# Handing the last sum and post-norm of every stage to the next one, in a four-layer hybrid decoder trunk on eight cores

### Which function is being tuned?

```python
def rms_norm(x, g):
    xf = x.astype(jnp.float32)
    y = xf * lax.rsqrt(jnp.mean(xf * xf, axis=-1, keepdims=True) + RMS_EPS)
    return (y * g.astype(jnp.float32)).astype(x.dtype)

def short_conv_mixer(x, w_in, w_dw, w_out):
    gate_b, gate_c, h = jnp.split(x @ w_in, 3, axis=-1)
    return (gate_b * causal_depthwise_conv(gate_c * h, w_dw)) @ w_out

def conv_ffn(x, w_up, w_dw, w_down):
    h = causal_depthwise_conv(x @ w_up, w_dw)
    g, u = jnp.split(h, 2, axis=-1)
    return (jax.nn.silu(g) * u) @ w_down

    for i in range(DEPTH):                       # x (8, 2048, 1024), D_FF 2816
        h = rms_norm(x, norm_g[i, 0])
        ...                                      # h = mixer i mod 3 of h
        x = x + rms_norm(h, norm_g[i, 1])
        h = conv_ffn(rms_norm(x, norm_g[i, 2]), ffn_w_up[i], ffn_w_dw[i], ffn_w_down[i])
        x = x + rms_norm(h, norm_g[i, 3])
```

### Which lines change?

- The last sum and the post-norm of the last tile of a projection or a down phase are returned as a pair of functions. The next stage runs the sum behind the matmuls of its first unit, and the Ln, the Exp and the 16 VectorE operations behind the evictions of that unit.
- Inside a projection the end of tile t comes behind the first unit's matmuls of tile t+1; sums of successive tiles use different PSUM banks. The factor of the last tile is written to SB16 instead of scratch slots 10 and 11.
- The convolution and pooling mixers take the squares of tiles 2 and 3 into six buffers, two or three after each unit, and their sums after the next unit. The convolution starts with tiles 0 and 1 of its first three weight blocks, then tiles 2 and 3 of these, and its scratch is triple-buffered.
- Attention in layer 0 runs four units of tile 0 with the sums of tile 1 in the second of them; in layer 3 the hand-over and the sums of tiles 2 and 3 are placed between units.
- The first weight block is requested without waiting for a part of X; the second now waits for it. All loads of X's second token tile are issued by SyncE.

```diff
-                  reads={0: [("X", 0, 512)], 2: [("X", 7 * S + 1536, 7 * S + 2048)]}.get(j, []),
+                  reads={1: [("X", 0, 512)], 2: [("X", 7 * S + 1536, 7 * S + 2048)]}.get(j, []),
...
-                    P.op("act" if t < 2 and c % 4 >= 2 else "sp",
+                    P.op("act" if t < 1 and c % 4 >= 2 else "sp",
...
+            RS9 = (SBf32[:, 2048:2560], ("SB16", 4096, 5120))
...
+            def prenorm_parts(l, j, t, sqt, rs_dst):
...
+                def sq(c):
+                    o = c * S + 512 * t
+                    sq_ap, sq_rg = sb16(sqt[c % len(sqt)])
+                    P.op("act", I("activation", out=sq_ap, in_=X[:, o:o + 512], func=AF.Square),
+                         reads=[("X", o, o + 512)], writes=[sq_rg])
+
+                def stat(c):
+                    sq_ap, sq_rg = sb16(sqt[c % len(sqt)])
+                    P.op("pe", I("matmul", SS[:, :], lhsT=ONES[:, :], rhs=sq_ap, start=(c == 0), stop=(c == 7)),
+                         reads=[sq_rg, ("ONES", 0, 128)], writes=[(SSn, 0, 512)])
+
+                def scaled():
+                    rs_ap, rs_rg = stats_to_rs(dst=rs_dst)
+                    for c in range(8):
+                        o = c * S + 512 * t
...
+                return sq, stat, scaled
+
+            def spread(parts, n0, per):
+
+                sq, stat, scaled = parts
+                out = {}
+                for c in range(8):
+                    out.setdefault(n0 + c // per, []).append(lambda c=c: sq(c))
+                    out.setdefault(n0 + c // per + 1, []).insert(c % per, lambda c=c: stat(c))
+                out[n0 + 7 // per + 1].append(scaled)
+                return out
...
-                SSp = (PS[ss_bank], "PS%d" % ss_bank)
+                SSt = [(PS[b], "PS%d" % b) for b in ss_banks]
...
-                    if pend[0] is not None:
+                    if m == 0 and tt > 0:
+                        finish(tt - 1)
+                    elif pend[0] is not None:
                         pend[0]()
...
-                def finish(tt):
-                    t0 = tok0 + 512 * tt
+                def last_sum():
                     pend[0]()
                     pend[0] = None
-                    rs_ap, rs_rg = stats_to_rs(SSp[0], SSp[1])
+
+                def finish(tt):
+                    last_sum()
+                    ops = post_ops(tt)
+                    if tt in deal_tiles:
+                        deal.extend(ops)
+                    else:
+                        for f in ops:
+                            f()
+                    if tt == bg_after and bg is not None:
+                        bg_list.extend(bg())
+
+                def post_ops(tt):
+                    t0 = tok0 + 512 * tt
+                    rs_ap, rs_rg = stats_to_rs(SSt[tt][0], SSt[tt][1], RS9 if tt == ntiles - 1 else None)
 
                     def res_add(m):
...
+                def tail():
+                    while bg_list:
+                        bg_list.pop(0)()
+                    return last_sum, lambda: post_ops(ntiles - 1)
+                return [[(lambda tt=tt, m=m: unit(tt, m)) for m in range(8)] for tt in range(ntiles)], tail
...
+                            if tail is not None:
+                                tail[0]()
...
+                            if tail is not None:
+                                for f in tail[1]():
+                                    f()
+                                tail = None
+                                if next_l is None and half == 1:
+                                    store_out(0, 1024, "ost0")
...
-                        ffn_down(l, 0, bg=prenorm_sum_units(l, 2, 1024, 2))
-                        if next_l is None:
-                            store_out(0, 1024, "ost0")
+                        tail = ffn_down(l, 0, bg=prenorm_sum_units(l, 2, 1024, 2))
                     elif next_l is not None:
-                        ffn_down(l, 1, bg=prenorm_sum_units(next_l, 0, 0, 2))
+                        return ffn_down(l, 1, bg=prenorm_sum_units(next_l, 0, 0, 2))
                     else:
-                        ffn_down(l, 1)
...
+                    pend = sq_sum(tt, m, ps, psn)
                     if tt == 1 and m >= first:
                         for f in pn[:6]:
                             f()
                         del pn[:6]
-                    pend = sq_sum(tt, m, ps, psn)
                     for _ in range(2):
                         if bg:
                             bg.pop(0)()
-                pend()
                 while bg:
                     bg.pop(0)()
-                for f in pn + postnorm_ops(1):
+                for f in pn:
                     f()
+
+                return pend, lambda: postnorm_ops(1, (SBf32[:, 2048:2560], ("SB16", 4096, 5120)))
 
...
+            def run_tail(tail):
+                tail[0]()
+                for f in tail[1]():
+                    f()
...
-                    run(qk_of(0, (0,)), 1)
+                    run(qk_of(0), 1, 1)
                     set_ones()
-                    run(qk_of(1, (0,)) + qk_of(0, (1,)) + qk_of(1, (1,)), 2)
+                    run(qk_of(1), 2)
                     run(qk_of(2), 3)
                 else:
                     W.hold(-1)
-                    run(qk_of(0), 2, 2)
-                    run(qk_of(1), 3, 2)
+                    run(qk_of(0, (0,)))
+                    run_tail(tail)
+                    run(qk_of(0, (1,)), 2, 0)
+                    run(qk_of(1, (0,)))
+                    run(qk_of(1, (1,)), 3, 0)
                     set_ones()
                     run(qk_of(2))
...
-            def convmix(l, pre_tiles=0):
-                prenorm(l, 0, 512 * pre_tiles, 4 - pre_tiles)
...
+            def convmix(l, pre_tiles=0, tail=None):
...
+                banks = (0, 1, 2, 3, 4, 6, 7)
...
+                    k3 = ui[0] % 3
+                    ui[0] += 1
+                    zo = k3 * ST
+                    to = (3 + k3) * ST
+                    hb, hb_rg = scr(6 + k3)
+                    bb_, bb_rg = scr(9 + k3)
...
+                first = [(i, tt) for i in range(3) for tt in (0, 1)] + [(i, 2) for i in range(3)] + [(i, 3) for i in range(3)]
+                rest = [(i, tt) for i in range(3, 8) for tt in range(4)]
+                behind = {**spread(prenorm_parts(l, 0, 2, range(6), rs_at(0)), 0, 3),
+                          **spread(prenorm_parts(l, 0, 3, range(6), rs_at(1)), 4, 3)}
+                dve_ops = []
+                W.hold(-1)
+                order = first + rest
+                for n, (i, tt) in enumerate(order):
+                    if n == 12:
+                        W.hold(None)
+                    pss = unit(i, tt)
+                    if n == 0 and tail is not None:
+                        tail[0]()
+                    gated(i, tt, pss, order[n - 1] if n else None, order[n + 1] if n < 31 else None)
+                    if n == 0 and tail is not None:
+                        dve_ops = tail[1]()
+                    for f in dve_ops[:8 if n < 2 else 16]:
+                        f()
+                    del dve_ops[:8 if n < 2 else 16]
+                    for f in behind.get(n, []):
+                        f()
+                return proj_postnorm(l, 1, "cwout", 8, 2, 0, S, 0, 0, 4, bg=lambda: prenorm_units(l, 2, 0, 2, sqt=(2, 3, 4)))
+
+            def poolmix(l, pre_tiles=0, tail=None):
                 UB = [(SCR, "SCR", 0, 1), (SCR, "SCR", 2064, 1), (SCR, "SCR", 4128, 1), (BIG.bitcast(F32), "BIG", 0, 2)]
...
-                late_sums = pre[2]
-                for (gi, cc) in first:
-                    for tt in (0, 1):
-                        inproj(gi, cc, tt)
-                        for f in late_sums[:2]:
-                            f()
-                        del late_sums[:2]
-                late_sums = pre[3]
-                for tt in (2, 3):
+                behind = {**spread(prenorm_parts(l, 0, 2, range(6), rs_at(0)), 0, 2)}
+                for n, fs in spread(prenorm_parts(l, 0, 3, range(6), rs_at(1)), 5, 2).items():
+                    behind.setdefault(n, []).extend(fs)
+                n = 0
+                for tts in ((0, 1), (2,), (3,)):
                     for (gi, cc) in first:
-                        inproj(gi, cc, tt)
-                        for f in late_sums[:3]:
-                            f()
-                        del late_sums[:3]
-                        if tt == 3:
-                            pooled(gi, cc, 0, S)
+                        for tt in tts:
+                            inproj(gi, cc, tt)
+                            if n == 0 and tail is not None:
+                                tail[0]()
+                            if n == 1 and tail is not None:
+                                for f in tail[1]():
+                                    f()
+                            for f in behind.get(n, []):
+                                f()
+                            n += 1
```

(121 more changed lines are left out.)

5 lines of the change are left out of this document (2 added, 3 removed).

### What does the profiler show before the change?

How to read it: one execution, slowest core, us unless ns; L and a number is a source line. 1 busy time by engine, 2 the same in 40 slices (tenths; PEclk the granted TensorE clock), 3 DMA queues, 4 the chain that set the end, 5 groups by cost and what they waited for, 6 DMA issues and landing times.

```text
span 3170.6 us, 50593 instructions; the slowest of 8 cores (3144.1 to 3170.6 us)
## 1 busy us (share of the span) xinstructions
PE 2998.2 (95%) x16568; PEld 1454.7 (46%) x16828; DVE 2198.2 (69%) x3315; ACT 2031.9 (64%) x3841; POOL 173.7 (5%) x333
## 2 busy tenths in 40 slices
PE   6999879999989999999989999999999987999997
PEld 3666534444434444444433444444466653444443
DVE  4444489779676579779756797797633348977873
ACT  4666679658632269759645697596466677965762
POOL 0000000000000000000000000000000000000000
PEclk9999999999989999999999999999999999999889
DMA  5211144444421364434423644344221114555453
GB/s 141 41 31 28 28 67 74 82 66 80 83 47 35 52 105 75 81 67 80 82 39 56 104 74 81 66 81 82 49 41 25 28 34 67 75 81 117 61 77 90
DMA packets 56129, 211.77 MB, mean 67 GB/s; under 512 B 6464, under 2 KB 7104, under 8 KB 55872
## 3 DMA queue, kind: packets, MB, share of 16 engines
q0 software_dynamic: 47232, 191.39, 36.5%
q1 hardware_dynamic: 6336, 12.94, 1.3%
q10 hardware_dynamic: 2304, 4.20, 0.4%
HBM read 391.47 MB, written 8.39 MB: 126 GB/s over the span
## 4 chain that ended last, share of the span: by engine, by line
PE 85%; DVE 5%; ACT 4%; issue 4%; DMA 1%; SPq 0%; ACTq 0%; another core or an unknown queue 0%; DVEq 0%
PE PS L137 85%; DVE SCR L137 3%; ACT SB L137 2%; ACT SCR L137 2%; DVE XN L137 1%; DMA X<-xT 1%; DVE X L137 1%; DVE SB L137 0%; DVE BIG L137 0%; ACT XN L137 0%; ACT BIG L137 0%; SPq L137 0%; ACTq L103 0%; DVEq L103 0%
## 5 line engine op out<-in xcount | busy, mean ns | idle before, releaser
L137 PE MATMUL PS<-XN,WB 128*128 128x512 bf16 x8013 | 1817.7, 384 | 24.5 <-DMA WB<-wqkv 8.1
L137 PEld LDWEIGHTS PS<-XN,WB 128*128 128x128 bf16 x8192 | 802.0, 99 | 999.0 <-issue 135.0
L137 DVE SCALAR_TENSOR_TENSOR SCR<-SCR,DWV 128x512 f32<-128x512 f32 x1408 | 967.3, 744 | 38.6 <-ACT SCR L137 34.9
L137 ACT ACTIVATE SCR<-PS 128x512 f32<-128x512 f32 (+1 forms) x1010 | 609.3, 608 | 446.8 <-PE PS L137 412.8
L137 PE MATMUL PS<-BIG,WB 128*128 128x512 bf16 x3562 | 811.4, 380 | 13.0 <-ACT SB L137 4.6
L137 PEld LDWEIGHTS PS<-BIG,WB 128*128 128x128 bf16 x3632 | 354.9, 98 | 426.0 <-issue 11.4
L137 ACT ACTIVATE SCR<-PS,DWV 128x512 f32<-128x512 f32 x704 | 486.4, 691 | 9.5 <-DVE BIG L137 0.3
L137 ACT ACTIVATE SCR<-SCR 128x512 f32<-128x512 f32 (+2 forms) x686 | 340.5, 522 | 72.1 <-DVE SCR L137 58.7
L137 DVE TENSOR_TENSOR BIG<-SCR 128x512 bf16<-128x512 f32 (+2 forms) x450 | 310.3, 691 | 89.8 <-ACT SCR L137 80.6
L137 ACT ACTIVATE SB<-PS 128x512 bf16<-128x512 f32 (+2 forms) x402 | 297.9, 741 | 31.3 <-PE PS L137 26.8
L137 ACT ACTIVATE BIG<-PS 128x512 bf16<-128x512 f32 (+1 forms) x284 | 169.0, 596 | 223.4 <-PE PS L137 223.3
(11 more groups left out here) (56 smaller groups left out, 925.7 us busy)
## 6 DMA issues: line engine op xcount, KB each, us to landing
WB<-wup POOLq DMA_DIRECT2D x176, 512.0 KB, 5.6
WB<-wdn POOLq DMA_DIRECT2D x64, 704.0 KB, 7.1
WB<-wqkv POOLq DMA_DIRECT2D x24, 768.0 KB, 7.6
WB<-wo POOLq DMA_DIRECT2D x16, 512.0 KB, 5.4
WB<-cwout POOLq DMA_DIRECT2D x16, 512.0 KB, 5.2
WB<-pwout POOLq DMA_DIRECT2D x16, 512.0 KB, 5.7
X<-xT SPq DMA_DIRECT2D x24, 256.0 KB, 14.7
WB<-cwin POOLq DMA_DIRECT2D x8, 768.0 KB, 6.8
```

The source lines that it names most:

```text
L137: return lambda e: getattr(e, fn)(*a, **k)
```

### What were the times without the change?

| | |
|---|---|
| time, median of 3 runs | 3149.77 us (3149.25 to 3284.46) |
| the profiled execution | 3172.3 us, span of its slowest core (6) 3170.6 us |
| spans of the 8 cores in it | 3144.1 to 3170.6 us |
| granted TensorE clock, cores 0 to 5 / 6 and 7 | 0.989 to 0.991 / 0.981 and 0.979 |
| TensorE (PE) busy | 2998.2 us, 95% |
| VectorE (DVE) busy | 2198.2 us, 69% |
| ScalarE (ACT) busy | 2031.9 us, 64% |
| chain that ended last | PE 85%, DVE 5%, ACT 4%, issue 4%, DMA 1% |

### What happened to the run time?

Faster: a run takes 0.62% less time than it did.

The changed kernel takes 3130.9 us (median of 5 executions) where the kernel before takes 3149.77 us: a ratio of 0.9938, 95% interval 0.9919 to 0.9958. It is 19 us faster, within 2%, where 47 us were forecast.

What follows compares the result with a forecast made beforehand. TensorE, busy for 95% of the span, was taken as the bound. Gains of 15 us (convolution), 11 (pooling), 13 (stage and tile ends), 4 (start) and 2 for each of two attention projections made 47 us: 3103 us, range 3072 to 3140.

Steps and rivals of the forecast that it cites:

- TensorE bounds the kernel: Whole kernel: TensorE is busy for 95% of the span, so only its idle or slow time at seams can be won.
- The seam at the convolution: Where the convolution begins: 13 us lost around 17 sums, plus slow matmuls behind; 15 us, nearly all regained.
- the clock behind the old gap: Convolution's start: the 28 matmuls behind the sums take 8.45 us where 6 would do.
- The pooling mixer, 11 us: TensorE idles 18.6 us in the 120 us around its start; squares spread one unit ahead should give back 11.
- The ends of stages and of projection tiles: FFN seams and projection tile ends: the last sum's share is 1.3 us at about 20 places, counted as 13 us.
- The start, 4 us: Kernel start: first weights cost 8.1 us of waiting; loads of X compete with them, so 4 us is counted.
- The projection behind attention, 4 us: It loses 8.6 us in 20 us, but ScalarE's evictions and squares set the pace; 2 us for each of two.
- The way to the other side: Post-norm operations start late, VectorE delays TensorE: 8 us lost at each of eight seams, 3214 us; slower has chance 0.04.

### Why the prediction came out wrong in size

**What made the kernel 19 us faster, and why not 47.** Three parts of the change win. With the new bodies of the convolution and pooling mixers alone (squares made ahead of their sums, new tile order), the median span of a core at full clock fell by 23.7 us (3145.3 to 3121.6). The earlier first weights with their order of units, alone, won 7.3 us. Issuing the square of a down-phase unit ahead of six post-norm operations cut 0.9 us from each of the first seven down phases, 6.5 together. These three make 37.5 us. The fourth part, from which the change has its name, is handing a stage's last sum and post-norm to the next stage, and it cost 17 us: with all hand-overs undone the kernel took 3113 us instead of 3131, and its median core span was 36.0 us below that of the kernel before. The main cause of the shortfall is the place of the hand-over in the FFN's up phases: with the sum moved from behind the first 16 matmuls to behind the first 8, and the post-norm ahead of the first evictions, nothing else altered, the kernel took 3112 us, 19 less, and so 38 us less than before the change.

**The mechanism.** A seam is the border between two stages. The 16 post-norm operations need VectorE for 10.1 us wherever they stand. At the seam to layer 1's second up phase VectorE in the changed kernel idled 3.1 us for the norm's factor and began them 6.2 us behind the seam; without hand-over it began 1.7 us behind it, with the early one 3.6 us. From there VectorE was busy in every microsecond of the up phase, so lost time was not made up inside it. ScalarE stood still until VectorE had made the input of the first SiLU (9.9 us in the changed kernel, 7.3 with the early hand-over, 5.6 without one), and its evictions stand behind that. TensorE met the debt as a wait of 0.6 us for a scratch eviction some 22 us into the phase and one of 1.4 us for the last gated product at the start of the down phase. With the early hand-over neither was there. The Trainium skill, on its page "VectorE: DVE Perf Modes" (section "The TRN2 errata — SBUF-src ops pay a fixed extra latency per instruction"), gives 691 ns for a float32 tensor_tensor of 512 elements. This case's trace comes close, with a mean of 682 ns for the 152 additions of the post-norms on core 5: the operations themselves were not slow, they began late.

**Point by point.**

- TensorE bounds the kernel, so the change can win only what TensorE idles or runs slowly at the seams. Right: all its waits fell by 21.0 us and the span of the cores compared by 20.6.
- The seam at the convolution, 15 us regained "since the sums are only moved". Half right. The gap went (16.4 us less at the end of the down phase), but the stage behind it grew by 10.0. Of these 3.5 are the 16 moved sums at 0.216 us, which the forecast had rightly taken off; the other 6.5 are in the main new waits on the scaling of tiles 2 and 3, with a granted clock of 0.83 in one stretch of 10 us: 40 and 24 matmuls ran in two stretches of 10 us that hold 48 elsewhere, which is 6.9 us at 0.216. Net 6.4 us, 0.9 of it from the changed order of squares. The forecast also expected 2.4 us from the clock behind the old gap. The input part took 166.3 to 167.9 us before, and its 768 matmuls at 0.216 us need 165.9, so there were only 0.4 to 2.0 to win on the cores at full clock. What failed here is the assumption that moved work meets no other limit: there VectorE sets the pace, with a scaling every 0.66 us. The wait on tile 3 stays with all hand-overs undone, the one on tile 2 does not.
- The pooling mixer, 11 us from squares made one unit ahead: 10.0 measured, but as the sum of two. The new body alone won 13.3 us (81.7 us instead of 95.0), and the hand-over took 3.3 back. That the number came out is luck in part.
- The ends of stages and of projection tiles, "about 20 such places" of 1.3 us, "of which I count 13 us". The main error, and the step that failed. It priced the wait that goes and not the delay that comes. Over the FFN, leaving out the down phase ahead of the convolution, the up phases grew by 8.0 us and the down phases fell by 9.5 (0.9 in each of six of these seven from the changed order of squares, which the forecast did not price), so what was booked as 13 us is 1.5, with 1.8 more in the convolution's and the pooling mixer's projections. The ends of a projection's inner tiles gave nothing: with them moved but no hand-over the convolution's projection took 72.1 us, as before. The size of the count was not absurd: with the early hand-over the FFN phases are 12.9 us shorter in all than with none (medians of the cores of both). That kernel gives much of it back elsewhere (5.0 us in layer 3's start, 5.1 in the pooling mixer, 3.4 in the convolution's input part, against 3.2 won in the two mixers' projections), so its median core span is only 4.3 us shorter than without hand-over.
- The start, 4 us, since the first weights cost 8.1 us of waiting: 7.3 measured with the start alone changed. The first matmul came only 1.2 us earlier; the rest fits the new order of the first units, where a wait of 6.2 us for squares is gone.
- The projection behind attention, 4 us for the two layers: no gain shown. On the cores at full clock it took 67.5 to 69.7 us before and 68.5 to 69.9 changed in layer 0, 69.0 to 69.3 and 68.9 to 70.2 in layer 3. What bounds it was not tried.
- Left out: layer 3's attention. Its first sums stood one unit behind squares that ScalarE made only after the hand-over's Ln and Exp. TensorE waited 1.9 and 1.1 us, the granted clock fell (0.69 over 5 us), and the start took 37.2 us instead of 31.1. With the old order put back there alone the start took 31.1 us and the median core span fell by 3.3 us, since 1.7 went back to the end of the down phase.
- The way to the other side that the forecast named had the right mechanism: the 16 operations start behind the next stage's first evictions, and the delay reaches TensorE through full buffers. It was set at 8 us lost at each of eight seams; moving the hand-over ahead gave back 20.8 us in the median core span, 2.6 for each of the eight. It deserved a term in the sum and not only a rival's chance.

### What carries over to other kernels?

Moving a short wait off the bounding engine is worth its length only if what depends on it does not start later. Where a second engine is busy for the whole next stage, hand work over at the earliest point at which its input is ready, and place it ahead of the stage's own first work on that engine; half a unit of matmuls and four evictions of difference were worth 19 us over eight phases here. When squares are made just ahead of their sums, look at what else stands between them on the squaring engine's queue. An early hand-over together with layer 3's old start was not tried, nor one that leaves out the two mixers, whose stages grew with it.

### What did the runs show of the hardware?

In the changed kernel, at the start of layer 3's attention (core 0), a wait of 1.94 us after a dense stretch was followed by matmuls 0.43 us apart instead of 0.22 (granted clock 0.69 over the 5 us around it, thus partly at the lower of the two levels, 1.2 GHz). All eight cores show it, with a granted clock of 0.91 from 2232 to 2252 us. Eight matmuls at that pace cost 1.7 us more than at full clock, nearly as much as the wait itself. At other seams waits of 1.1 to 1.3 us left the clock of their stretch at 1.00 (the kernel before, core 2, 1390 to 1400 us). What separates the two was not tried.
